# Hybrid attention block on eight cores: the normalised input of the last eight token tiles turned by DMA instead of TensorE

## What was changed

The first eight tiles are turned as before. For the last eight, TensorE's transposes and ScalarE's copies are gone, and SyncE's queue issues a DMA with `transpose=True` from `xn` straight into `hT`, as soon as the normalised tile is written. These DMAs stand among the loads of x. The projections of chunks 2 and 3 wait for them, and so does VectorE before it overwrites an `xn` buffer.

```diff
+N_PET = 8
     for s in range(NT + 5):
         pe = tensor(s)
-        if s + 1 < NT:
+        if s + 1 < N_PET:
             pe = pe[0:6] + [("xt", s + 1)] + pe[6:]
...
-        act = ([("xc", s)] if s < NT else []) + ([("sin", 1)] if s == 0 else [])
+        act = ([("xc", s)] if s < N_PET else []) + ([("sin", 1)] if s == 0 else [])
...
+    d_hT = [sem(f"d_hT{i}") for i in range(2)]
...
+        def turn_h(t):
+
+            e.wait_ge(v_xn, t + 1)
+            engine.dma_start(out=hT[:, :, t * 128:(t + 1) * 128], in_=xn[t % 2], transpose=True).then_inc(d_hT[t % 2], 16)
+
...
         for t in range(NXB, NT):
             e.wait_ge(v_xn, t - NXB + 1)
             load_x(t)
+            if t - NXB >= N_PET:
+                turn_h(t - NXB)
+        for t in range(NT - NXB, NT):
+            turn_h(t)
...
         def hT_ready(c):
-            for t in range(4 * c, 4 * c + 4):
+            for t in range(4 * c, min(4 * c + 4, N_PET)):
                 evacuated(("xt", t))
+            if 4 * c >= N_PET:
+                for i in range(2):
+                    e.wait_ge(d_hT[i], 16 * (2 * c + 2 - N_PET // 2))
...
                 e.wait_ge(g_xrs, t + 1)
-                if t >= 2:
+                if t >= N_PET + 2:
+                    e.wait_ge(d_hT[t % 2], 16 * ((t - N_PET) // 2))
+                elif t >= 2:
                     filled(("xt", t - 2))
```

## What the kernel has to compute

```python
h = rmsnorm(x, g_in)                      # x: (8, 2048, 1024) float32
proj = h @ w_in                           # 1024 -> 6320, split into eleven parts
c_q, c_kv, k_r, z_mla, q_g, k_g, v_g, a_lr, z_gla, gate_mla, gate_gla = split(proj)
q  = rmsnorm(c_q) @ w_uq                  # 8 heads, rotary on 32 of 96 channels
kv = rmsnorm(c_kv) @ w_ukv
y_mla = (causal_attention(q, k, v) * silu(z_mla)) @ w_proj_mla
y_gla = (rmsnorm(gated_linear_attention(q_g, k_g, v_g, a_lr)) * silu(z_gla)) @ w_proj_gla
out = rmsnorm(x + (sigmoid(gate_mla) * y_mla + sigmoid(gate_gla) * y_gla) @ w_out)
```

## Where the time went without the edit

| what | before |
|---|---|
| timed runs | 772.51, 863.9 and 880.5 us, median 863.9 |
| the profiled execution | 772.32 us, span of its slowest core 770.8 us |
| PE busy | 724.5 us, 94% of the span |
| ACT busy | 444.1 us, 58% |
| DVE busy | 392.3 us, 51% |
| DMA | 47.56 MB, mean 62 GB/s |
| transposes (L826), 128 of them | 11.4 us of PE, starts from 12.7 to 73.6 us |
| PE idle before them | 10.6 us for the copies of L1051, 4.4 us for the normalisation of L1326 |
| copies to `hT` (L1051), 16 of them | 16.2 us of ACT |

### One profiled run, no edit

The page is one execution under the profiler, slowest core; times in us unless marked ns, Lnnn a source line. Parts: engine busy times, 40 slices in busy tenths (PEclk is TensorE's granted clock), DMA queues, the critical chain, the costliest instruction groups (busy, mean ns, idle before and its releaser), DMA issues.

```text
span 770.8 us, 12506 instructions; the slowest of 8 cores (766.3 to 770.8 us)
## 1 busy us (share of the span) xinstructions
PE 724.5 (94%) x3892; PEld 354.0 (46%) x3892; DVE 392.3 (51%) x647; ACT 444.1 (58%) x798; POOL 59.9 (8%) x153
## 2 busy tenths in 40 slices
PE   3788988989999999999999999899999999999996
PEld 2534444444444444433345666444444444444442
DVE  5667554564355131366648888623222243333676
ACT  6577578888888798666667777432222111111544
POOL 4212010000000000000002332310000000000000
PEclk9999999999999999999999999999999999999999
DMA  7986080000000000600060000399020200000697
GB/s 159 228 194 117 6 133 17 4 15 1 1 15 1 1 1 1 109 1 0 1 110 2 3 1 2 65 177 211 14 55 0 55 1 0 1 1 1 197 305 261
DMA packets 12704, 47.56 MB, mean 62 GB/s; under 512 B 2513, under 2 KB 3025, under 8 KB 10594
## 3 DMA queue, kind: packets, MB, share of 16 engines
q0 software_dynamic: 3312, 19.47, 15.3%
q1 hardware_dynamic: 9330, 27.32, 11.6%
HBM read 56.28 MB, written 8.39 MB: 84 GB/s over the span
## 4 chain that ended last, share of the span: by engine, by line
PE 77%; ACT 7%; issue 6%; DMA 4%; DVE 4%; POOL 1%; ACTq 0%; DVEq 0%; SPq 0%; POOLq 0%
PE psum L984 14%; PE psum L913 9%; PE psum L897 7%; PE psum L994 7%; PE psum L979 7%; PE psum L867 6%; PE psum L885 5%; PE psum L800 5%; DMA arena<-x 4%; PE psum L973 4%; PE psum L904 2%; PE psum L763 2%; ACT arena L1096 2%; PE psum L778 1%; ACT arena L1111 1%
## 5 line engine op out<-in xcount | busy, mean ns | idle before, releaser
L1096 ACT ACTIVATE arena<-psum 128x1024 bf16<-128x1024 f32 (+1 forms) x160 | 146.1, 935 | 30.3 <-PE psum L867 16.1
L1186 ACT ACTIVATE arena<-psum 128x512 f32<-128x512 f32 x64 | 38.2, 597 | 155.3 <-PE psum L984 155.3
L984 PE MATMUL psum<-arena 128*128 128x512 bf16 x512 | 121.0, 379 | 0.0
L867 PE MATMUL psum<-arena 96*128 96x512 bf16 (+1 forms) x320 | 89.1, 347 | 2.4 <-ACT arena L1096 2.0
L913 PE MATMUL psum<-arena 128*128 128x512 bf16 x384 | 89.0, 379 | 1.3 <-ACT arena L1152 1.3
L885 PE MATMUL psum<-arena 128*128 128x512 bf16 (+1 forms) x320 | 84.7, 346 | 5.5 <-DVE arena L1374 5.5
L984 PEld LDWEIGHTS psum<-arena 128*128 128x128 bf16 x512 | 50.0, 98 | 60.7 <-issue 0.5
L800 PE MATMUL psum<-arena 128*128 128x512 bf16 x256 | 74.0, 378 | 0.8 <-ACT arena L1020 0.4
L979 PE MATMUL psum<-arena 128*128 128x512 bf16 x256 | 60.5, 379 | 0.0
L897 PE MATMUL psum<-arena 128*128 128x512 bf16 x256 | 58.2, 380 | 0.4 <-DVE arena L1311 0.4
L1479 DVE SCALAR_TENSOR_TENSOR arena<-arena,psum 128x512 bf16<-128x512 f32 x32 | 22.0, 688 | 70.8 <-ACT arena L1186 70.8
(11 more groups left out here) (153 smaller groups left out, 1049.9 us busy)
## 6 DMA issues: line engine op xcount, KB each, us to landing
arena<-x SPq DMA_DIRECT2D x32, 512.0 KB, 6.6
arena<-w_blocks POOLq DMA_DIRECT2D x16, 1024.0 KB, 11.1
out<-arena SPq DMA_DIRECT2D x15, 512.0 KB, 4.5
arena<-w_cq POOLq DMA_DIRECT2D x3, 256.0 KB, 11.1
arena<-arena SPq DMA_DIRECT2D x12, 64.0 KB, 2.3
arena<-w_uq POOLq DMA_DIRECT2D x1, 576.0 KB, 8.6
arena<-w_ckv POOLq DMA_DIRECT2D x1, 512.0 KB, 18.9
arena<-w_ukv POOLq DMA_DIRECT2D x1, 512.0 KB, 13.8
```

Of the source, the lines that this page charges most:

```text
L867: mm = engine.matmul(bank(b + m)[:, n0:512], lhsT=Kall[0:96, i, kt * 128:(kt + 1) * 128], rhs=Qall[0:96, i, c * 512 + n0:(c + 1) * 512], s ...
L984: mm = engine.matmul(bank(b), lhsT=wg[:, kc, cols], rhs=hT[:, kc, sl], start=(kc == 0), stop=(kc == 7))
L1096: engine.activation(out=PT[u % NPT][:, :, n0:512], in_=bank2(b)[:, :, n0:512], func=AF.Exp, scale=SCALE).then_inc(B.drained[b], 1)
L1186: engine.activation(out=yt[n % 2], in_=bank(b), func=AF.Tanh, scale=0.5).then_inc(B.drained[b], 1)
```

## Expected

The prediction took TensorE to set the pace where the change acts: of at most 6.8 us removed (3.5 us of transposes plus waits of 0.83 and 2.48) it counted on 4 to 5, so 772.3 - 4.5 gives 768 us, range 761 to 784.

## On the chip

Change in run time: +1.7%.

The kernel became slower: 784.3 us against 773.1 us (medians of six runs each). The ratio is 1.0166, with a 95% interval from 1.0115 to 1.0217.

What follows compares the result with a forecast made beforehand.

Steps and rivals of the forecast that it cites:

- TensorE sets the pace here: Where the change acts: TensorE works through the latent projections, stopping only briefly, mostly before a transpose whose PSUM bank is not emptied.
- 4 to 5 of the 6.8 us removed from it: TensorE: eight transposes, 3.5 us, plus waits of 0.83 and 2.48 us, 6.8 us at most; 4 to 5 counted on.
- the waits in front of the transposes: TensorE, before two of the eight removed transpose groups: waits of 0.83 and 2.48 us go with them.
- a transfer takes 3 to 7 us: SyncE's queue: each of eight added 256 KB transposing transfers estimated at 3 to 7 us, with no row pricing one.
- the loads of x on the same queue: Transfers run behind x on a busy queue; the 512 KB loads of x land in 6.6 us.
- there is slack until chunk 3's projections at about 81 us: Tile 15 is written by 72.6 us, its chunk's first matmuls follow at about 81; 7 us off TensorE eats most slack.
- each normalisation now waits for the transfer of two tiles before: Normalisations of the late tiles: each waits for the transfer of two tiles before, behind x; no separate time given.
- later stages keep their length: Stages after the changed stretch: unchanged in length, so 772.3 - 4.5 gives 768 us.
- The way to a slower kernel that was named: Transfers of some 8 us, serial from about 45 us; chunk some 28 us late, about 800 us; slower by over 2%: 0.19.

## Looking back

### Why the prediction was wrong

The main cause of the slowdown: the DMA transfers of the last tiles share the DMA engines with a 2 MB load of weights and get hardly any bytes through while it runs, and VectorE, which has only two buffers for normalised tiles, must wait for one of them before it can go on to its next work. Tile 13's transfer took 14.75 us. VectorE waited 8.18 us for it before it could write tile 15, with the copy of the keys queued behind, and TensorE waited 11.47 us for that copy instead of 1.77 (core 3). Moving the weight load behind the transfers brought the kernel from a ratio of 1.0166 to 1.0034; four buffers instead of two, with transfers as late as ever, brought it to 1.0013. Either one takes away about four fifths of the loss or more.

Point by point:

- **That TensorE sets the pace here, so that 4 to 5 of the 6.8 us removed from it would come off the kernel: wrong.** With no transfer at all, only the transposes taken out, the kernel was faster by 0.13% (ratio 0.9987, interval 0.9974 to 1.0), about 1 us, hardly clear of no change at all. On core 3 TensorE gained 5.6 us up to the values of the first head pair, then waited 1.35 us longer for VectorE's key copy, and after this stop its granted clock was at 0.50 for a while, which gave back 2.9 us; by the medians of the eight cores it gained 3.9 us, waited 1.35 us longer and lost 1.4 us after the stop. VectorE was the busy engine there (3.80 of the 4 us from 72 to 76 in the kernel before): from the rotary products to the end of the key copy it worked 12.6 us without a wait, with the transposes and without them, and TensorE already stood 1.77 us for it. The prediction read only the waits in front of the transposes, of which it left out one of 0.43 us, and not the next wait on TensorE's way. That the clock would fall no term of it had; why it fell on five of the eight cores and not on three stays open.
- **That a transfer takes 3 to 7 us: right alone, wrong where it mattered.** With nothing beside it the transposing transfer lands in 3.1 us. The estimate was taken from a plain transfer of 256 KB (2.1 us) and the loads of x (6.6 us), and did not ask what else moves at that moment. Beside the weights, 200 packets of 7.6 KB and 140 of about 250 B went through between 64.5 and 75 us, and the transfers got 0.03 of 1.54 MB. The prediction feared the loads of x on the same queue. That was right in part: with the weight load moved away, a transfer issued behind a load of x and an earlier transfer took 6.9 us, and tile 8's took 10.35 us behind a load of x and beside other weights. For tile 13, which cost the most, x was already in, and the weights on the other queue were the trouble.
- **That there is slack until chunk 3's projections at about 81 us: the wrong reader.** The first to need a transfer was not the projection but VectorE, for the buffer. The prediction did say that each normalisation now waits for the transfer of two tiles before; it gave that wait no time and did not follow what stands behind it on VectorE. It was 8.18 us, and the key copy stood behind it. With four buffers instead of two TensorE waited at most 2.9 us for chunk 3, and 0.49 us on the slowest core, so the slack itself was nearly enough.
- **That later stages keep their length: right.** From the second value matmuls to the end a core took 672 to 674 us before and after.
- **The way to a slower kernel that was named, transfers of 8 us one after another and about 800 us: right in direction, wrong in mechanism.** Plain copies of the same tiles in the same place lost nearly as much (ratio 1.0146), so the transposition was not the cause, and with nothing beside it a transfer landed in 3.1 us, so a long time of each by itself was not either.

The sum on core 3, from TensorE's timeline: it came to the value matmuls 73.61 - 72.12 = 1.5 us earlier (5.6 with no transfer; the difference is about the stop of 4.12 us behind tile 8's transfer, which ran for 10.35 us beside other weight loads and a load of x), stopped 11.47 - 1.77 = 9.7 us longer, and lost 6.40 - 3.45 = 2.95 us to the low clock after it. That makes 11.15 us, and its second value matmuls start at 109.14 instead of 97.99 us.

### What to carry to other kernels

Before work moves from a compute engine to a DMA, look at what else is on the DMA engines in that stretch, on every queue, and in packets of what size: a transfer of many small packets that landed in 3 us alone took 15 beside a bulk load here. Then ask who waits for it first, and that may be not its reader but, as here, the writer of the buffer it reads from; another buffer, or a later bulk load, may be worth more than the work that is moved. And time taken off an engine counts only up to its next wait for another engine.

### What the runs showed of the hardware

- A tile of 128 x 1024 bf16 that a DMA transposes from SBUF to SBUF moves as 1,056 packets, all under 512 B, and lands in 3.1 us with nothing beside it. A plain copy of it in pieces of 128 elements behaves alike (2.9 us).
- Issuing a transposing transfer holds SyncE's queue for 1.22 us at best and for 8.48 us beside the weight load, where the plain copy's issue takes 0.60 us (median) and 1.10 us at most.
- The granted clock of TensorE can fall after stops that look harmless. In the kernel before it stood for 1.77 us and the clock stayed at 1.00, 2.4 GHz. With the transposes taken out and no transfer in their place core 3 stood for 3.12 us, with the granted clock at 0.50, 1.2 GHz, right after. The windows of that kernel (core 3; PE, PEld, DVE, ACT, POOL busy, granted clock, DMA share, GB/s) show the low clock while TensorE is busy without a break:

```profile
72.00:76.00 4.00, 4.00 (x11) 1.39 (x10) 0.00 (x0) 1.08 (x2) 0.00 (x0) 0.50 0.29 67
76.00:80.00 4.00, 4.00 (x16) 1.60 (x15) 1.29 (x2) 1.41 (x3) 0.00 (x0) 0.80 0.00 0
```

Six matmuls of the projections took 2.76 us there and 1.46 us in the kernel before, and the stretch 2.9 us more. The length of the stop alone does not decide it: on three cores of the same execution a stop of 3.11 or 3.12 us was followed by a clock of 1.00, and with four buffers for the normalised tiles core 3 stood for only 2.29 us and had 0.50 right after.
